# Forgetting attention inside a hybrid block: row products spread over key steps, totals copied by ScalarE, reciprocals by head pairs

## The chip, the cores and the metric

The kernel runs on one core of a Trainium2 chip. The metric is the device time of one execution in microseconds, the median of several runs. In what follows PE is TensorE, DVE is VectorE, ACT is ScalarE, POOL is GpSimd and SP is SyncE.

## The reference

One layer of a hybrid network on 1024 tokens of width 1024. The change lies in the attention group alone; the rest (projection, recurrence, output product, retrieval among 16384 experts) is not touched.

```python
def forgetting_attention(q, k, v, log_f):       # 8 heads of 64
    F = cumsum(log_f, axis=1)
    logits = q k^T * dh**-0.5 + F[query] - F[key]   # key <= query
    p = softmax(logits, axis=-1)
    return p v
```

## The kernel before, in words

The program is a chain of stages: `project`, `recur`, `attend`, `mix_out`, `score`, `experts_up`, `experts_down`. Each stage writes one instruction list for each engine by hand, and every engine works through its list in order; semaphores (`wait_ge`, `then_inc`) tie the lists together. No scheduler moves anything. `attend` (from line 561) is the stage of the change.

`attend` works head by head, `FH` = 8 heads. For each head PE forms the logits twice. First as rows, one query on each partition, to find each query's maximum: `row_logits(h, i)`, twelve pieces (`PIECES`, `ST` = 12), each two products and, for the block on the diagonal, a third with a mask, into one of three PSUM banks (`LOGIT_BANKS`, tile `logits_then_mixed_then_query`, which the profile cuts to `ts_then_mixed_then_query`). The keys of the pieces, numbered 0 to 11, are 128, 256, 384, 512, 512, 128, 512, 256, 512, 384, 512 and 512. DVE reads each bank with a maximum (`top`, line 914, tile `row_tops`), which frees it. When all twelve are read, DVE splits the maxima in a high and a low part (`split_tops`, lines 919 to 926), PE turns them (`turn_tops`, line 740), and DVE writes them as extra rows of the queries (`place_tops`, line 932).

Then the logits come again, keys on the partitions, with the maximum already subtracted: `key_logits(h, i)` (lines 755 to 760), twelve key steps 0 to 11, 512, 384, 256 and 128 queries wide for the first half of the queries, then five of 512, and 384, 256, 128 for the second half. ACT takes the exponential (`exp`, line 850) into a ring of probability buffers, and PE weighs the values (`weigh`, line 775) into `mixed_values`, one PSUM bank for each half. Half of the 128 columns that `weigh` multiplies with are ones, so 64 partitions of `mixed_values` hold a head's output and the other 64 its totals. `finish(h, half)` on DVE takes the reciprocal of the totals (line 945) and multiplies (line 947) into `foxT`, which is the tile `x_proj_then_attention`. Even heads have their output on partitions 0 to 63, odd ones on 64 to 127, so that two heads fill one slice of `foxT`.

The keys and queries of a head are split in a high and a low part two heads ahead: `high(h + 2)` on ACT behind the third exponential (lines 832, 833), `low(h + 2)` on DVE (lines 895, 897), copies on POOL (`copy`). After certain heads ACT squares a slice (`square`), POOL adds the squares, and DVE scales the slice (`gain`, line 904).

The order of PE within head h: key step i, then the weighing of step i-1, and behind step 4 the whole block of twelve row pieces of head h+1. The order of DVE: the second half's finish of head h-1, the twelve readings for head h+1, the split of the tops, the first half's finish of head h, the placing of the tops, the low parts, the gain. A piece waits until DVE has read the piece three places before it:

```python
def logit_bank(n):
    if n >= LOGIT_BANKS:
        pe.wait_ge(logit_read, n - LOGIT_BANKS + 1)
    return n % LOGIT_BANKS
```

## Time and profile before

| What | Value |
|---|---|
| median of three runs | 2778.24 us (2774.32 to 2781.14) |
| the profiled execution, its time | 2773.48 us |
| its span, first to last instruction | 2771.7 us |
| busy over the span: PE, weight loads, DVE, ACT, POOL | 97%, 86%, 84%, 45%, 53% |
| mean granted TensorE clock | 0.989 |
| attention stage, from the first key step to the first output product | 302.86 to 467.06 us |
| key step 4 of head 2 and of head 3, start on PE | 349.60 and 370.10 us |

The times in rows are microseconds from the start of the span. In a timeline a row gives start, length, engine, line, instruction and tiles, and in brackets how long the engine was idle before it and who ended that. The ends of matmuls are modelled and lie over the starts of the next ones, so the spacing of PE's work is read from start to start. In the table by windows an engine's column is its busy time in the stretch, followed by the number of its instructions; the columns are length, PE, weight loads, DVE, ACT, POOL, the granted clock as a share of 2.4 GHz, and DMA.

### The profile page before, as it was taken

How to read it: one execution, taken by the hardware profiler on the slowest of the kernel's cores; microseconds unless marked ns; L12 is line 12 of the kernel's file. 1: busy time of each engine (PE TensorE's matmuls, PEld its weight loads, DVE VectorE, ACT ScalarE, POOL GpSimd, SP SyncE). 2: the span in 40 equal slices, each digit the busy share in tenths (PEclk: the TensorE clock that was granted, in tenths of full speed). 3: DMA queues.
4: the chain of work that ended last, by engine and by line, in shares of the span. 5: the costliest groups of instructions: out<-in, count | busy, mean ns of one | idle time of the engine just before them, and what ended most of it. 6: DMA issues, size and time to landing. Idle time of an engine off the chain costs nothing. (4 is left out here: it accounts for less than half of the span.)

```text
span 2771.7 us, 40166 instructions
## 1 busy us (share of the span) xinstructions
PE 2686.2 (97%) x14987; PEld 2379.1 (86%) x14987; DVE 2326.1 (84%) x4092; ACT 1259.3 (45%) x2551; POOL 1458.9 (53%) x937
## 2 busy tenths in 40 slices
PE   7999899989999999999999999998999999999998
PEld 6777666679999999999999999997888888788887
DVE  4197797449989999888888797777999999999997
ACT  4244443223322224888898888863222222222222
POOL 1022321014248876666676666663657666666662
PEclk9999899999999999999999999999999999999999
DMA  4110101233248886999999999999999999999995
GB/s 119 46 38 23 61 1 34 81 93 101 66 152 299 301 300 228 362 395 379 391 383 397 378 386 397 388 378 369 382 390 376 391 384 391 383 391 385 388 380 219
DMA packets 332131, 762.67 MB, mean 275 GB/s; under 512 B 23248, under 2 KB 158416, under 8 KB 329376
## 3 DMA queue, kind: packets, MB, share of 16 engines
q0 software_dynamic: 111104, 403.02, 38.7%
q1 hardware_dynamic: 220112, 353.67, 35.9%
q10 hardware_dynamic: 720, 3.41, 0.3%
q8 instruction: 119, 1.95, 0.3%
q14 instruction: 76, 0.62, 0.1%
HBM read 667.73 MB, written 92.27 MB: 274 GB/s over the span
## 5 line engine op out<-in xcount | busy, mean ns | idle before, releaser
L2094 POOL DMA_INDIRECT v_rows<-in_peer_v,row_numbers x336 | 539.1, 1604 | 324.8 <-DVE y_rest L2167 176.1
L1729 PE MATMUL expert_pre<-h2T,wq_then_uT_hi 128*128 128x320 f32 x4096 | 670.9, 313 | 15.5 <-ACT wq_then_uT_hi L1763 12.8
L1843 POOL DMA_INDIRECT u_rows<-in_peer_u,row_numbers x384 | 548.3, 1428 | 247.4 <-DVE row_weights L1863 163.1
L1729 PEld LDWEIGHTS expert_pre<-h2T,wq_then_uT_hi 128*128 128x128 f32 x4096 | 610.0, 188 | 18.5 <-issue 18.4
L2224 PE MATMUL expert_out<-v_hi,w_hi 128*128 128x512 f32 x1280 | 501.0, 391 | 14.0 <-DVE w_lo L2145 14.0
L1863 DVE CUSTOM_DVE_ANT_0 u_rows<-u_rows,h_rows_kept 128x1024 f32<-128x1024 f32 x384 | 494.3, 1318 | 21.8 <-DMA u_rows<-in_peer_u,row_numbers 21.1
L2224 PE MATMUL expert_out<-v_lo,w_hi 128*128 128x512 f32 x1280 | 500.3, 391 | 0.0
L2224 PE MATMUL expert_out<-v_hi,w_lo 128*128 128x512 f32 x1280 | 499.9, 391 | 0.0
L1729 PE MATMUL expert_pre<-h2T,wq_then_uT_lo 128*128 128x320 f32 x2048 | 342.5, 309 | 0.6 <-POOL wq_then_uT_lo L1832 0.6
L2167 DVE SCALAR_TENSOR_TENSOR y_rest<-v_rows,row_weights,y_rest 128x1024 f32<-128x1024 f32 x256 | 327.2, 1283 | 17.8 <-DMA v_rows<-in_peer_v,row_numbers 17.4
L1729 PEld LDWEIGHTS expert_pre<-h2T,wq_then_uT_lo 128*128 128x128 f32 x2048 | 310.7, 188 | 1.3 <-POOL wq_then_uT_lo L1832 0.8
L2224 PEld LDWEIGHTS expert_out<-v_hi,w_hi 128*128 128x128 f32 x1280 | 241.5, 189 | 66.6 <-DVE w_lo L2145 16.3
L2224 PEld LDWEIGHTS expert_out<-v_hi,w_lo 128*128 128x128 f32 x1280 | 241.7, 189 | 50.6
L2114 ACT ACTIVATE w_hi<-pick_memory 128x640 fp32r<-128x640 f32 x128 | 94.6, 739 | 418.9 <-DVE pick_memory L2138 411.1
L2224 PEld LDWEIGHTS expert_out<-v_lo,w_hi 128*128 128x128 f32 x1280 | 241.6, 189 | 50.1
L1795 ACT ACTIVATE gated_second_hot<-gated_second_hot,routeT,minus_second_and_gate 128x128 f32<-128x128 f32 x640 | 265.9, 503 | 0.2
L2112 ACT ACTIVATE v_hi<-pick_memory 128x1024 fp32r<-128x1024 f32 x128 | 134.9, 1054 | 219.0 <-PE expert_out L2224 102.5
L1787 ACT ACTIVATE gated_second_hot<-iota,minus_second_and_gate 128x128 f32<-128x128 f32 x640 | 206.0, 409 | 0.0
L1777 ACT ACTIVATE expert_acts<-expert_pre 128x320 f32<-128x320 f32 x256 | 111.5, 436 | 202.4 <-PE expert_pre L1729 170.3
L1763 ACT ACTIVATE wq_then_uT_hi<-wq_then_u 128x1024 fp32r<-128x1024 f32 x127 | 134.9, 1062 | 120.6 <-DMA wq_then_u<-in_peer_u_turned 119.0
L1930 DVE TENSOR_TENSOR wq_then_uT_lo<-wq_then_u,wq_then_uT_hi 128x1024 fp32r<-128x1024 f32 x82 | 100.5, 1225 | 97.8 <-ACT wq_then_uT_hi L1763 91.2
L2151 DVE TENSOR_TENSOR v_lo<-pick_memory,v_hi 128x1024 fp32r<-128x1024 f32 x128 | 156.5, 1222 | 17.6 <-ACT v_hi L2112 17.6
(345 smaller groups left out, 4131.2 us busy)
## 6 DMA issues: line engine op xcount, KB each, us to landing
wq_then_u<-in_peer_u_turned SPq DMA_DIRECT2D x128, 512.0 KB
pick_memory<-in_peer_v SPq DMA_DIRECT2D x128, 512.0 KB
pick_memory<-acts_dram SPq DMA_DIRECT2D x128, 320.0 KB
acts_dram<-expert_acts SPq DMA_DIRECT2D x124, 320.0 KB
pick_memory<-gates_dram SPq DMA_DIRECT2D x31, 1280.0 KB
gates_dram<-pick_memory SPq DMA_DIRECT2D x19, 2048.0 KB
wq_then_u<-in_peer_wq SPq DMA_DIRECT2D x32, 512.0 KB, 4.0
w_in_columns<-in_w_in SPq DMA_DIRECT2D x20, 512.0 KB, 4.0
```

Of the source, the lines that this page charges most:

```text
L1729: last = nc.tensor.matmul(pre[:, (2 * c + half) % 4, 0:WIDTH], part[:, c % 2, k], m.h2T[:, t, k, HALVES[half]], start=n == 0, stop=n == le ...
L1763: A(uhi[:, c % 2], u[c % U_RING], ACT.Copy).then_inc(uhi_done, 1)
L1777: A(act_out[:, c % 2, half * WIDTH:(half + 1) * WIDTH], pre[:, (2 * c + half) % 4, 0:WIDTH], ACT.Gelu_apprx_tanh).then_inc(act_done, 1)
L1787: last = A(second[:, g % SLOTS, j], m.iota[:], ACT.Abs, bias=minus[:, i % 2, 0, first + j:first + j + 1])
L1795: last = A(second[:, g % SLOTS, j], second[:, g % SLOTS, j], ACT.Relu, scale=minus[:, i % 2, 1, first + j:first + j + 1], bias=routeT[:, i ...
L1843: pool.indirect_dma_start(rows[:, k % RING], None, table, bass.IndirectOffsetOnAxis(ap=m.row_of[:, f, slot:slot + 1], axis=0)).then_inc(fe ...
L1863: v.tensor_tensor_reduce(out=rows[:, k % RING], in0=rows[:, k % RING], in1=m.h2_kept[:, f], scale=1.0, scalar=0.0, op0=ALU.mult, op1=ALU.a ...
L2094: pool.indirect_dma_start(rows[:, k % ROW_RING], None, d.peer_v, bass.IndirectOffsetOnAxis(ap=m.row_of[:, f, slot:slot + 1], axis=0)).then ...
L2112: nc.scalar.activation(vhi[:, n % 2, c], vt[x % V_RING], ACT.Copy).then_inc(vhi_done, 1)
L2151: v.tensor_tensor(vlo[:, n % 2, c], vt[x % V_RING], vhi[:, n % 2, c].bitcast(F32), ALU.subtract).then_inc(vlo_done, 1)
L2167: v.scalar_tensor_tensor(out=m.y_of(f), in0=rows[:, k % ROW_RING], scalar=m.row_weight[:, f, slot:slot + 1], in1=m.y_of(f), op0=ALU.mult, ...
L2224: last = nc.tensor.matmul(out[:, bank], a[:, n % 2, c, tokens], e[:, n % 2, c, cols], start=opens and c == 0 and k == 0, stop=closes and c ...
```

## The change

There are three edits, all in `attend`.

1. The twelve row pieces of head h+1 no longer stand in one block behind key step 4. `ROWS_AT` puts 1, 2, 1, 2, 2, 2, 1 and 1 of them behind key steps 0 to 7. The turning of the tops stays behind step 8.
2. For heads 0 to 5 (`PAIRED`) ACT copies each half of `mixed_values` out of PSUM, the totals into `totals` and the output into `foxT` (`keep_fox`: the first half behind the seventh exponential of the same head, the second behind the fourth of the next). The weighing of the next head now waits for these copies instead of DVE's finish. DVE takes one reciprocal and one product over 128 partitions for two heads (`finish_pair`). Heads 6 and 7 keep `finish`. `PROBS` goes from 6 to 5, and the square of the third attention slice moves from head 6 to head 7.
3. DVE's list is reordered: `low(h + 2)` stands before the reading of piece 4, the pair's second half, in even heads, before the reading of piece 6, and the placing of the tops directly behind their split, ahead of the finish.

```diff
-    LOGIT_BANKS, PROBS, SLOTS, HALF0 = 3, 6, 3, 4
-    TURN_AT, FINISH_AT = 8, 0
+    LOGIT_BANKS, PROBS, SLOTS, HALF0 = 3, 5, 3, 4
+    ROWS_AT, PAIRED = (1, 2, 1, 2, 2, 2, 1, 1), FH - 2
+    TURN_AT = 8
...
-        inverse = sb("inverse_totals", [P, HALF])
+        totals = sb("totals_then_inverse", [P, 2, HALF])
...
+        raw_kept = Counted(m.v_kept, PAIRS + 1)
+        raw_through = lambda h, half: 2 * (2 * h + half) + 2
+        fox_through = lambda h, half: 2 * (h // 2) + half + 1 if h < PAIRED else PAIRED + 2 * (h - PAIRED) + half + 1
...
-                 5: [("fox", 1)], 6: [("fox", 2)]}
+                 5: [("fox", 1)], 7: [("fox", 2)]}
...
                     if j == 0:
-                        if h:
-                            pe.wait_ge(fox_done, 2 * h - 1 + half)
+                        if 0 < h <= PAIRED:
+                            raw_kept.wait(pe, raw_through(h - 1, half))
+                        elif h:
+                            pe.wait_ge(fox_done, fox_through(h - 1, half))
                         else:
                             pe.wait_ge(f_kept, 2 * SLOTS)
...
-                        if i == HALF0 and h + 1 < FH:
-                            for j in range(ST):
+                        if i < len(ROWS_AT) and h + 1 < FH:
+                            for j in range(sum(ROWS_AT[:i]), sum(ROWS_AT[:i + 1])):
                                 row_logits(h + 1, j)
...
+                def keep_fox(h, half):
+                    here, there = half_rows(h)
+                    act.wait_ge(weighed, ST * h + (HALF0 if half == 0 else ST))
+                    if h >= 2:
+                        act.wait_ge(fox_done, fox_through(h - 2, half))
+                    A(totals[here, half], mixed[there, half], ACT.Copy).then_inc(raw_kept.semaphore, 1)
+                    A(foxT[here, h // 2, half * HALF:(half + 1) * HALF], mixed[here, half], ACT.Copy
+                      ).then_inc(raw_kept.semaphore, 1)
...
                         exp(h, i)
                         if i == 2 and h >= 1 and h + 2 < FH:
                             high(h + 2)
+                        if i == 3 and 0 < h <= PAIRED:
+                            keep_fox(h - 1, 1)
+                        if i == 6 and h < PAIRED:
+                            keep_fox(h, 0)
                         if i == 4:
                             for kind, c in after.get(h, []):
                                 square(kind, c)
...
+                def finish_pair(p, half):
+                    raw_kept.wait(dve, raw_through(2 * p + 1, half))
+                    v.reciprocal(totals[:, half], totals[:, half]).then_inc(inverse_done, 1)
+                    dve.wait_ge(inverse_done, 2 * p + half + 1)
+                    of = foxT[:, p, half * HALF:(half + 1) * HALF]
+                    v.tensor_tensor(of, of, totals[:, half], ALU.mult).then_inc(fox_done, 1)
+
                 def finish(h, half):
                     dve.wait_ge(weighed, ST * h + (HALF0 if half == 0 else ST))
-                    if 2 * h + half:
-                        dve.wait_ge(fox_done, 2 * h + half)
+                    dve.wait_ge(fox_done, fox_through(h, half) - 1)
                     here, there = half_rows(h)
-                    v.reciprocal(inverse[here], mixed[there, half]).then_inc(inverse_done, 1)
-                    dve.wait_ge(inverse_done, 2 * h + half + 1)
-                    v.tensor_tensor(foxT[here, h // 2, half * HALF:(half + 1) * HALF], mixed[here, half], inverse[here],
-                                    ALU.mult).then_inc(fox_done, 1)
...
                 low(2)
                 for h in range(FH):
+                    if h > PAIRED:
+                        finish(h - 1, 1)
                     for i in range(ST):
-                        if i == FINISH_AT and h:
-                            finish(h - 1, 1)
+                        if i == 4 and h >= 1 and h + 2 < FH:
+                            low(h + 2)
+                        if i == 6 and 0 < h <= PAIRED and h % 2 == 0:
+                            finish_pair(h // 2 - 1, 1)
                         if h + 1 < FH:
                             top(h + 1, i)
                     if h + 1 < FH:
                         split_tops(h + 1)
-                    finish(h, 0)
-                    if h + 1 < FH:
                         place_tops(h + 1)
-                    if h >= 1 and h + 2 < FH:
-                        low(h + 2)
+                    if h >= PAIRED:
+                        finish(h, 0)
+                    elif h % 2:
+                        finish_pair(h // 2, 0)
                     for kind, c in after.get(h, []):
                         gain(kind, c)
                 finish(FH - 1, 1)
```

DVE, head 2, as it was: the finish of head 1's second half, the readings, the split of the tops, the finish of the first half, the placing of the tops, the low parts, the gain.

```order
L945 RECIPROCAL inverse_totals<-mixed_values 64x512 [waits fox_done,values_weighed]
L947 TENSOR_TENSOR x_proj_then_attention<-mixed_values,inverse_totals 64x512 [waits inverse_done_then_fox_lo]
L914 TENSOR_REDUCE row_tops<-logits_then_mixed_then_query 128x1 [waits logit_made,raw_tops_done_then_fox_hi]
L914 TENSOR_REDUCE row_tops<-logits_then_mixed_then_query 128x1 [waits logit_made] x11
L919 TENSOR_TENSOR row_tops<-row_tops 128x4 [waits logit_read]
L924 CAST row_tops_hi_lo<-row_tops 128x8 [waits logit_made,raw_tops_done_then_fox_hi]
L926 TENSOR_TENSOR row_tops_hi_lo<-row_tops,row_tops_hi_lo 128x8 [waits row_tops_done]
L945 RECIPROCAL inverse_totals<-mixed_values 64x512 [waits fox_done,values_weighed]
L947 TENSOR_TENSOR x_proj_then_attention<-mixed_values,inverse_totals 64x512 [waits inverse_done_then_fox_lo]
L932 SCALAR_TENSOR_TENSOR q_hi_and_rows<-logits_then_mixed_then_query,pattern 16x1024 [waits logit_made]
L895 TENSOR_TENSOR k_lo_and_rows<-kT,k_hi_twice 64x1024 [waits logit_read,logit_T_made,qk_hi_done]
L897 TENSOR_TENSOR q_hi_and_lo<-qT,q_hi_and_lo 64x1024
```

The same place now, from the first reading.

```order
L934 TENSOR_REDUCE row_tops<-logits_then_mixed_then_query 128x1 [waits logit_made,raw_tops_done_then_fox_hi]
L934 TENSOR_REDUCE row_tops<-logits_then_mixed_then_query 128x1 [waits logit_made] x3
L915 TENSOR_TENSOR k_lo_and_rows<-kT,k_hi_twice 64x1024 [waits logit_T_made,qk_hi_done]
L917 TENSOR_TENSOR q_hi_and_lo<-qT,q_hi_and_lo 64x1024
L934 TENSOR_REDUCE row_tops<-logits_then_mixed_then_query 128x1 [waits logit_made] x2
L962 RECIPROCAL totals_then_inverse<-totals_then_inverse 128x512 [waits v_kept_then_fox_raw]
L965 TENSOR_TENSOR x_proj_then_attention<-x_proj_then_attention,totals_then_inverse 128x512 [waits inverse_done_then_fox_lo]
L934 TENSOR_REDUCE row_tops<-logits_then_mixed_then_query 128x1 [waits logit_made] x6
```

The low parts have moved from behind the readings to between the fourth and the fifth, and the pair's reciprocal (128 partitions) stands between the sixth and the seventh.

PE, head 2, as it was: key step 4, the weighing of step 3, and the first two of the twelve pieces for head 3, whose wait `logit_read` is the one for a bank.

```order
L755 MATMUL logits_T<-q_hi_and_lo,k_hi_twice 128x512 [waits prob_done]
L757 MATMUL logits_T<-q_hi_and_rows,k_lo_and_rows 128x512
L775 MATMUL mixed_values<-probs_T,values_and_ones 128x128 [waits prob_done]
L729 MATMUL logits_then_mixed_then_query<-k_hi_twice,q_hi_and_lo 128x128 [waits logit_read,qk_lo_done,qk_hi_copied]
L731 MATMUL logits_then_mixed_then_query<-k_lo_and_rows,q_hi_and_rows 128x128
L734 MATMUL logits_then_mixed_then_query<-later_keys,unit 128x128
L729 MATMUL logits_then_mixed_then_query<-k_hi_twice,q_hi_and_lo 128x256 [waits logit_read]
L731 MATMUL logits_then_mixed_then_query<-k_lo_and_rows,q_hi_and_rows 128x256
L734 MATMUL logits_then_mixed_then_query<-later_keys,unit 128x128
```

PE now, head 2: pieces 6 and 7 behind key step 4, then key step 5, the weighing of step 4, and pieces 8 and 9 (of piece 9 the first product).

```order
L734 MATMUL logits_then_mixed_then_query<-k_hi_twice,q_hi_and_lo 128x512 [waits logit_read]
L736 MATMUL logits_then_mixed_then_query<-k_lo_and_rows,q_hi_and_rows 128x512
L734 MATMUL logits_then_mixed_then_query<-k_hi_twice,q_hi_and_lo 128x256 [waits logit_read]
L736 MATMUL logits_then_mixed_then_query<-k_lo_and_rows,q_hi_and_rows 128x256
L739 MATMUL logits_then_mixed_then_query<-later_keys,unit 128x128
L760 MATMUL logits_T<-q_hi_and_lo,k_hi_twice 128x512 [waits prob_done]
L762 MATMUL logits_T<-q_hi_and_rows,k_lo_and_rows 128x512
L782 MATMUL mixed_values<-probs_T,values_and_ones 128x512 [waits prob_done,v_kept_then_fox_raw]
L734 MATMUL logits_then_mixed_then_query<-k_hi_twice,q_hi_and_lo 128x512 [waits logit_read]
L736 MATMUL logits_then_mixed_then_query<-k_lo_and_rows,q_hi_and_rows 128x512
L734 MATMUL logits_then_mixed_then_query<-k_hi_twice,q_hi_and_lo 128x384 [waits logit_read]
```

The block is gone: key steps and weighings stand behind pieces that wait for DVE's readings.

ACT, head 2, as it was, from the split of the next keys and queries on.

```order
L832 ACTIVATE k_hi_twice<-kT 64x1024 [waits logit_T_made]
L833 ACTIVATE q_hi_and_lo<-qT 64x1024
L850 ACTIVATE probs_T<-logits_T 128x128 [waits values_weighed,logit_T_made]
L850 ACTIVATE probs_T<-logits_T 128x512 [waits values_weighed,logit_T_made]
L841 ACTIVATE squares_T<-gateT 128x1024 [waits squares_added]
```

ACT now at the same place.

```order
L839 ACTIVATE k_hi_twice<-kT 64x1024 [waits logit_T_made]
L840 ACTIVATE q_hi_and_lo<-qT 64x1024
L866 ACTIVATE probs_T<-logits_T 128x128 [waits values_weighed,logit_T_made]
L855 ACTIVATE totals_then_inverse<-mixed_values 64x512 [waits values_weighed]
L856 ACTIVATE x_proj_then_attention<-mixed_values 64x512
L866 ACTIVATE probs_T<-logits_T 128x512 [waits values_weighed,logit_T_made]
```

The two copies of the preceding head's second half stand between the fourth and the fifth exponential.

## Rows read from the trace of the kernel before

**Rows 1.** Windows, head 3's period: length, busy by engine, granted clock.
```profile
366.00:387.00 21.00, 19.81 (x92) 13.82 (x92) 19.32 (x24) 8.72 (x15) 4.14 (x4) 1.00 0.00 1
```

**Rows 2.** Timeline of PE, heads 2 and 3: start, length, instruction, [idle before].
```profile
358.05 0.79 PE L755 MATMUL logits_T<-q_hi_and_lo,k_hi_twice 128*128 128x512 f32 x1
...
359.37 0.79 PE L755 MATMUL logits_T<-q_hi_and_lo,k_hi_twice 128*128 128x512 f32 x1
...
366.03 0.48 PE L755 MATMUL logits_T<-q_hi_and_lo,k_hi_twice 128*128 128x512 f32 x1
...
368.76 0.23 PE L760 MATMUL logits_T<-later_keys_T,unit 128*128 128x128 f32 x1
...
370.10 0.59 PE L755 MATMUL logits_T<-q_hi_and_lo,k_hi_twice 128*128 128x512 f32 x1
370.53 0.39 PE L757 MATMUL logits_T<-q_hi_and_rows,k_lo_and_rows 112*128 112x512 f32 x1
371.79 0.49 PE L775 MATMUL mixed_values<-probs_T,values_and_ones 128*128 128x128 f32 x2 [0.87 <-ACT probs_T L850]
372.03 0.31 PE L729 MATMUL ts_then_mixed_then_query<-k_hi_twice,q_hi_and_lo 128*128 128x128 f32 x1
...
375.35 0.39 PE L729 MATMUL ts_then_mixed_then_query<-k_hi_twice,q_hi_and_lo 128*128 128x256 f32 x1
...
375.75 0.45 PE L729 MATMUL ts_then_mixed_then_query<-k_hi_twice,q_hi_and_lo 128*128 128x512 f32 x1
...
376.27 0.44 PE L729 MATMUL ts_then_mixed_then_query<-k_hi_twice,q_hi_and_lo 128*128 128x384 f32 x1
```

**Rows 3.** Timeline of ACT, head 3.
```profile
370.40 1.04 ACT L833 ACTIVATE q_hi_and_lo<-qT 64x1024 fp32r<-64x1024 f32 x1
```

**Rows 4.** Timeline of DVE, heads 2 to 4.
```profile
364.29 1.22 DVE L895 TENSOR_TENSOR k_lo_and_rows<-kT,k_hi_twice 64x1024 fp32r<-64x1024 f32 x1 [0.21 <-DVE q_hi_and_rows L932]
...
366.79 0.76 DVE L904 TENSOR_SCALAR gateT<-gateT,lru_vectors 128x1024 f32<-128x1024 f32 x1
...
372.67 6.15 DVE L914 TENSOR_REDUCE row_tops<-ts_then_mixed_then_query 128x1 f32<-128x128 f32 x12 [1.02 <-PE ts_then_mixed_then_query L734]
...
379.45 3.35 DVE L945 RECIPROCAL inverse_totals<-mixed_values 64x512 f32<-64x512 f32 x1
...
383.62 1.23 DVE L932 SCALAR_TENSOR_TENSOR q_hi_and_rows<-ts_then_mixed_then_query,pattern 16x1024 fp32r<-16x1024 f32 x1
```

**Rows 5.** Waits of PE, 303 to 476 us: total, times, longest.
```profile
PE mixed_values L775 <- ACT probs_T L850: 6.1, 12, 0.9
```

**Rows 6.** Line 729 (row logits): what its loads and products waited for.
```profile
  DVE row_tops L914: 5.2, 21
```

**Rows 7.** Groups by line, 200 to 520 us: busy, mean ns.
```profile
L945 DVE RECIPROCAL inverse_totals<-mixed_values 64x512 f32<-64x512 f32 x16 | 53.7, 3355 | 10.7 <-PE mixed_values L775 10.4
...
L525 DVE RECIPROCAL x_proj_then_attention<-x_proj_then_attention 128x1024 f32<-128x1024 f32 x3 | 19.7, 6555 | 0.1
...
L825 ACT ACTIVATE k_lo_and_rows<-mixed_values 16x512 fp32r<-16x512 f32 x6 | 3.1, 576 | 3.4 <-POOL q_hi_and_rows L647 3.4
```

**Rows 8.** Timeline of PE, head 0: the second key step.
```profile
303.98 0.63 PE L755 MATMUL logits_T<-q_hi_and_lo,k_hi_twice 128*128 128x384 f32 x1
```

**Rows 9.** Timeline of DVE, head 0.
```profile
305.35 1.22 DVE L895 TENSOR_TENSOR k_lo_and_rows<-kT,k_hi_twice 64x1024 fp32r<-64x1024 f32 x1
```

**Rows 10.** Timeline of PE, end of head 6.
```profile
447.64 0.27 PE L740 MATMUL ts_then_mixed_then_query<-ident,row_tops_hi_lo 128*112 128x128 f32 x1
...
452.68 0.67 PE L775 MATMUL mixed_values<-probs_T,values_and_ones 128*128 128x512 f32 x1 [0.33 <-ACT probs_T L850]
```

**Rows 11.** Windows, head 0: busy by engine, then granted clock.
```profile
302.00:303.00 1.00, 0.14 (x1) 0.15 (x1) 0.79 (x2) 0.00 (x0) 0.00 (x0) 0.50 0.00 0
```

**Rows 12.** Timeline of PE, head 6.
```profile
429.84 0.49 PE L755 MATMUL logits_T<-q_hi_and_lo,k_hi_twice 128*128 128x512 f32 x1
...
435.57 0.58 PE L755 MATMUL logits_T<-q_hi_and_lo,k_hi_twice 128*128 128x512 f32 x1
```

11 lines of the change are left out of this document (8 added, 3 removed).

## Prediction

> **What bounds the kernel now.** The change touches one stage, the forgetting attention, about 303 to 467 us. I read the table by windows first. In head 3's period TensorE (PE) shows 19.81 us busy of 21.00 at the full granted clock, VectorE (DVE) 19.32, ScalarE (ACT) 8.72 [rows 1]: two engines are nearly full, so the timeline must say which one ends the period. On PE, in the wide key steps, one step follows the other in 1.32 us (358.05 to 359.37) with no gap shown [rows 2]: PE streams there and sets the pace. Its gaps stand elsewhere. It waits 0.87 us for an exponential before the fourth weighing, at 371.79 [rows 2], because ACT splits the next key and query first (the second copy starts at 370.40 and takes 1.04 [rows 3]); all such waits for probabilities in the stage are 6.1 us, 12 of them [rows 5]. And inside the block of twelve row products the loads wait 21 times, 5.2 us in all, for DVE to read a bank [rows 6]. DVE reads the twelve products back to back (6.15 us) and does its long work, reciprocals of 3.35 us, while PE is in key steps that do not need it [rows 4]. So PE is the bound, and the present order keeps DVE's long instructions away from PE's use of the three logit banks. Those are what a reader should see: who needs DVE, and when.
>
> **The change, part by part.** Each number is microseconds; "piece" is one of the twelve row products of the next head.
>
> *Removed: the gaps above.* Pieces now stand between key steps, so each wait for a probability has work in front of it: up to 6.1 back [rows 5]. Of the bank waits in the block, 0 to 5.2 come back; a load's wait partly lies behind a product still running, so I take 3. Together **-9.1**, between -6.1 and -11.3.
>
> *DVE's work falls.* Twelve reciprocals and products of 64 partitions become six of 128. A reciprocal of 512 elements took 3355 ns on 64 partitions; one of 1024 elements on 128 took 6555, half of which is 3.28 [rows 7], so the time goes by length and a pair costs what one head did. With its product and what lies between, one finish takes 379.45 to 383.62, 4.17 [rows 4]. Six times 4.17 is 25 us of DVE work gone; it is worth nothing by itself, since PE sets the pace. *ACT's copies* are 24 at about 0.58 (a 512-element copy out of PSUM [rows 7]), 14 us in all, on an engine with 12 us free in each head: nothing, as long as a piece stands in front of the weighing that waits. *Five probability buffers instead of six*: an exponential reuses the buffer of the step five before, whose weighing is four steps old: nothing. PE's new wait for the copies has ACT two steps ahead of it: nothing. POOL's copies and the DMA queue keep their order and their causes.
>
> *Moved: the pieces, past DVE's long work.* This is the cost. With three banks, piece n must wait until DVE has read piece n-3, and everything behind it on PE, the key steps too, waits with it.
>
> Term A, the split before piece 4's reading. DVE now does the two subtractions (364.29 to 366.79, 2.50 [rows 4]) between pieces 3 and 4, and they need ACT's second copy, which ends at 371.44 [rows 3], 2.62 after the third key step's last product (368.76 plus 0.06 [rows 2]). So piece 4 is read, and piece 7 may start, 2.62 + 2.50 + 0.51 (a mean reading, 6.15 / 12) + 0.3 for three handovers = 5.9 after that product. What PE has to do until then: from 368.82 to the end of the fifth key step's products (370.53 + 0.23) without the pieces, 1.94; pieces 3, 4 and 6 at 0.52 each (375.75 to 376.27); piece 5 at 0.40 or less (375.35 to 375.75); the 128-wide weighing, 0.24 (371.79 to 372.03) [rows 2]. That is 4.14, so PE waits **1.8**. It happens in heads 1 to 5: **+9.0**, between 6.5 and 11.5 if a wait is 0.5 off.
>
> Term B, the pair's reciprocal, between the readings of pieces 5 and 6 in heads 2, 4 and 6. From the end of reading 5, piece 9 is free after 4.17 + 0.51 + 0.15 = 4.8. Piece 7 has started just before, and PE has only piece 7, a key step of 1.32 and piece 8: 2.24 [rows 2, 4]. It waits 2.6 to 2.7: **+8.0**, between 6.5 and 9.5.
>
> Term C, the tops. The last piece now ends one key step before the tops are turned, where the block ended five before. DVE needs 0.3 to see it, 0.51, and 0.63 for the split of the tops (378.82 to 379.45 [rows 4]), 0.15 back; PE has 1.38. About 0.2 in seven heads: **+1.5**.
>
> Term D, head 0. The first row product of head 1 used to come at the fifth key step; now it follows the first, which ends at 303.98 [rows 8], but the subtractions it needs end where the next ones start, at 305.35 [rows 9]: **+1.5**.
>
> Term E, head 7. Head 6's first finish now stands after the placing of the tops instead of before it. From the turned tops PE reached the first weighing of head 7 in 5.04 with 0.33 of waiting [rows 10], 4.71 of work; DVE now needs 0.3 + 1.23 + 4.17 + 0.2 = 5.9. With the second half behind it: **+1.2**.
>
> Sum: 21.2 - 9.1 = **+12.1**.
>
> *The clock.* While PE waits for head 0's tops it is busy for 0.14 of the microsecond from 302, and the granted clock there is 0.50, that is 1.2 GHz [rows 11]. In head 6, after sixteen one-column products and a short wait, the first four key steps took 5.73 (429.84 to 435.57 [rows 12]) where head 3's took 4.07 (366.03 to 370.10 [rows 2]): a fall of the clock cost 1.66. There are now eight waits of 1.8 to 2.7. None to all of them may do this, 0 to 13; a single 0.87 did not. I take one more fall than before, **+1.7**. The Trainium skill, "TensorE: Matmul & The Clock Gate", Part 1: The HAM clock gate, says the same against this change: the slow clock is the default and only activity releases it; by that rule, if every wait counts, the sum would be the one of the second rival below.
>
> In all +13.8. The profiled execution took 2773.48, so its like would be 2787.3; the three runs' median, 2778.24, stands 4.8 above it, and I forecast against that: **2792.0**. Nothing after the stage starts on its own time, so I let the whole difference through.
>
> **Rivals.** A measurement of this kernel can tell about 0.3%, 8.3 us, from no change.
>
> *Faster: DVE was the bound after all.* For it: 19.32 of 21.00 busy, and DVE loses 4.17 in most heads. If the readings keep up with the pieces, because DVE is early enough that its long work meets fewer than three waiting pieces, only the removed gaps count: 2778.2 - 9.1 = 2769. It decides at a DVE block of about 2.3 us, PE's work from piece 7 to 9. Against it: 4.17 is longer, and PE shows no gap in the wide steps [rows 2]. The Trainium skill, "Perfetto Trace Analysis", Identifying the Most-Contended Engine, speaks for this rival: it ranks TensorE by its weight loads (13.82 here) and VectorE by its busy share, so VectorE would be the one to relieve. Chance 0.12.
>
> *The clock falls at each wait.* Eight times 1.66 on +12.1: +25.4, 2804. For it: the one wait of this size that the trace holds was followed by half clock [rows 11]. Against it: the busy stretches between the waits are longer than there. Chance 0.10.
>
> *Gain and cost meet.* Each of the eight waits is a microsecond shorter than I make it, since DVE's readings run closer or ACT's copy comes earlier relative to PE: +12.1 - 8 = +4, 2782. For it: A and B are differences of long chains. Chance 0.20.
>
> **How the numbers follow.** The forecast has 0.58; its own range, from the ends of A, B, the gaps and the clock, is 2784 to 2800. To hold 8 in 10 the range takes in most of "gain and cost meet" and half of the clock rival: 2776 to 2806; the faster rival stays out. Chances: slower 0.68 (forecast and clock), same 0.20, faster 0.12.
>
> **What would show it.** Right: PE's loads at the row products wait for the maxima some 15 to 20 us in all, once in every head from 1 to 6 and twice in heads 2 and 4; the waits for probabilities fall below 1 us; DVE's busy time drops by about 25; even heads take about 23 to 24, odd ones about 21. Wrong: no wait of over a microsecond at pieces 7 and 9, or a head's period below 20.

## The result, and the profile after

The changed kernel takes **2797.76 us** (median of 6 runs, 2792.6 to 2803.37) against 2775.24 for the kernel before (6 runs beside them, 2771.29 to 2781.14): a ratio of 1.0088 with a 95% interval of 1.0073 to 1.0102, **22.5 us slower**. The forecast was 2792.0 in 2776 to 2806; the sign, the place and the kind of loss came as forecast, the sizes of several terms did not, the clock's above all.

The loss lies in the attention stage. From the first key step to the first output product it took 164.20 before and 187.11 after, +22.91. What follows took between 2301 and 2311 in the twelve traces of this document, with no relation to the stage, so stages and medians need not agree to better than some microseconds. The profiled execution of the changed kernel is one of its longer ones (2803.28). Its six executions have mean granted clocks of 0.982 to 0.987, and the two longest have 0.982 and 0.984, so the falls of the clock described below are probably not equally many in each. The table by windows of that stage, first of the kernel before, then of the changed one, there with head 3's period from its key step 4 to the next head's (length, PE, weight loads, DVE, ACT, POOL, granted clock):

```profile
302.86:467.06 164.20, 158.06 (x711) 110.38 (x712) 137.13 (x163) 62.33 (x114) 29.52 (x22) 0.97 0.00 1
```

```profile
303.66:490.77 187.11, 166.97 (x712) 116.62 (x713) 118.06 (x151) 77.33 (x138) 38.72 (x22) 0.91 0.00 1
381.86:406.41 24.55, 22.24 (x92) 15.73 (x91) 16.02 (x22) 11.24 (x21) 6.16 (x5) 0.86 0.00 0
```

Read three things here. DVE lost 19 us of work, and it bought nothing. PE's time without a product in flight is the length less its busy time: 6.14 before, 20.14 after, **+14.0**. And PE's busy time for the same products grew by **8.9**, while the granted clock fell from 0.97 to 0.91: the same work took longer. The two make up the 22.9. Head 3's row answers to [rows 1]: 24.55 from key step 4 to key step 4 where it was 20.76 (370.10 to 390.86), DVE far from full now, and the clock at 0.86 in place of 1.00.

The waits of PE in the changed kernel, 300 to 500 us (total, times, longest), answer to [rows 5]:

```profile
PE ts_then_mixed_then_query L734 <- DVE row_tops L934: 17.6, 8, 2.5
...
PE ts_then_mixed_then_query L734 <- issue: 1.2, 1, 1.2
PE mixed_values L782 <- DVE x_proj_then_attention L973: 1.2, 1, 1.2
```

The row of [rows 5], waits for probabilities, is gone from PE. In its place stand eight waits at row pieces (line 734) for DVE's maxima, five at piece 7 (2.29 to 2.31 each) and three at piece 9 (1.74, 2.46, 1.89), then head 0's wait for its subtractions, which the profile puts down to "issue", and head 7's for the finish. Head 4 holds one of each kind; its PE timeline (start, length, instruction, in brackets the wait before):

```profile
407.42 0.40 PE L736 MATMUL ts_then_mixed_then_query<-k_lo_and_rows,q_hi_and_rows 80*128 80x512 f32 x1
410.11 0.38 PE L734 MATMUL ts_then_mixed_then_query<-k_hi_twice,q_hi_and_lo 128*128 128x256 f32 x1 [2.29 <-DVE row_tops L934]
...
412.11 0.40 PE L736 MATMUL ts_then_mixed_then_query<-k_lo_and_rows,q_hi_and_rows 80*128 80x512 f32 x1
414.97 0.44 PE L734 MATMUL ts_then_mixed_then_query<-k_hi_twice,q_hi_and_lo 128*128 128x384 f32 x1 [2.46 <-DVE row_tops L934]
```

DVE's timeline of the same stretch (it answers to [rows 4]) shows what PE waited for:

```profile
406.13 1.22 DVE L915 TENSOR_TENSOR k_lo_and_rows<-kT,k_hi_twice 64x1024 fp32r<-64x1024 f32 x1 [0.40 <-ACT q_hi_and_lo L840]
407.38 1.95 DVE L917 TENSOR_TENSOR q_hi_and_lo<-qT,q_hi_and_lo 64x1024 fp32r<-64x1024 f32 x1
409.36 0.89 DVE L934 TENSOR_REDUCE row_tops<-ts_then_mixed_then_query 128x1 f32<-128x512 f32 x2
410.17 3.34 DVE L962 RECIPROCAL totals_then_inverse<-totals_then_inverse 128x512 f32<-128x512 f32 x1
413.54 0.77 DVE L965 TENSOR_TENSOR x_proj_then_attention<-x_proj_then_attention,totals_then_inverse 128x512 f32<-128x512 f32 x1
414.23 2.07 DVE L934 TENSOR_REDUCE row_tops<-ts_then_mixed_then_query 128x1 f32<-128x512 f32 x4
```

Piece 4 is read behind the subtractions, and PE's piece 7 starts at 410.11; piece 6 is read behind the pair's reciprocal and product, and piece 9 starts at 414.97. One row differs from [rows 4]: the second subtraction takes 1.95 (up to 2.06 in other heads), where it took 1.22.

The clock, by windows in head 3 and in head 4 (the column behind POOL's is the granted clock, 1.00 for 2.4 GHz):

```profile
380.00:385.00 5.00, 3.27 (x19) 2.53 (x17) 3.97 (x4) 4.69 (x7) 3.12 (x2) 1.00 0.00 0
385.00:392.00 7.00, 6.42 (x15) 4.65 (x16) 2.99 (x6) 0.85 (x2) 2.90 (x3) 0.51 0.00 0
392.00:397.00 5.00, 5.00 (x20) 3.04 (x19) 2.06 (x6) 2.72 (x5) 0.00 (x0) 1.00 0.00 0
412.00:415.00 3.00, 0.54 (x4) 0.11 (x2) 2.97 (x4) 0.00 (x0) 1.76 (x1) 1.00 0.00 0
415.00:419.00 4.00, 4.00 (x10) 2.59 (x11) 1.31 (x3) 1.78 (x3) 0.00 (x0) 0.59 0.01 4
```

PE is idle at full clock (412 to 415), and about when it works again the clock is at 1.2 GHz, here for 3.4 us, in head 3 for 6.8. Such a stretch is called a fall of the clock from here on. After head 0 there are six of them, behind six of the eight waits: at 337, 361 (6.8), 385 (6.8), 415.5, 436 and 463.5. Of the other two waits, head 2's at piece 9 lies inside the stretch that began at 361, and head 4's at piece 7 passed without a fall. The kernel before had one fall after head 0, at 431.5.

### The profile page after: what moved, and what is told of

It is laid out like the page before. It is cut to its first block and busy times, and to the rows that moved or that the text cites. A ratio compares the mean times of both kernels' runs of the same rounds, so it can differ in the third digit from the quotient of the medians.

```text
span 2801.5 us, 40176 instructions
## 1 busy us (share of the span) xinstructions
PE 2699.3 (96%) x14987; PEld 2386.2 (85%) x14987; DVE 2307.8 (82%) x4080; ACT 1277.2 (46%) x2575; POOL 1479.0 (53%) x937
## 3 DMA queue, kind: packets, MB, share of 16 engines
q8 instruction: 119, 1.95, 0.3%
## 5 line engine op out<-in xcount | busy, mean ns | idle before, releaser
L2124 POOL DMA_INDIRECT v_rows<-in_peer_v,row_numbers x336 | 545.9, 1625 | 321.9 <-DVE y_rest L2197 184.6
L1759 PE MATMUL expert_pre<-h2T,wq_then_uT_hi 128*128 128x320 f32 x4096 | 673.0, 313 | 14.9 <-ACT wq_then_uT_hi L1793 12.5
L1759 PEld LDWEIGHTS expert_pre<-h2T,wq_then_uT_hi 128*128 128x128 f32 x4096 | 612.0, 189 | 17.7 <-issue 17.6
L2254 PE MATMUL expert_out<-v_hi,w_hi 128*128 128x512 f32 x1280 | 501.3, 392 | 16.8 <-DVE w_lo L2175 16.7
L2254 PEld LDWEIGHTS expert_out<-v_hi,w_hi 128*128 128x128 f32 x1280 | 241.2, 188 | 72.8 <-DVE w_lo L2175 22.9
L1747 PE MATMUL spread_ps<-gated_second_hot,first_hot 128*128 128x128 f32 x1280 | 168.5, 274 | 0.0
## 6 DMA issues: line engine op xcount, KB each, us to landing
pick_memory<-in_peer_v SPq DMA_DIRECT2D x128, 512.0 KB, 10.4
pick_memory<-gates_dram SPq DMA_DIRECT2D x31, 1280.0 KB, 17.6
```

The source lines that it names most:

```text
L1747: last = nc.tensor.matmul(spread_ps[:, g % 2, j], first_hot[:, g % SLOTS, j], second[:, g % SLOTS, j], start=True, stop=True)
L1759: last = nc.tensor.matmul(pre[:, (2 * c + half) % 4, 0:WIDTH], part[:, c % 2, k], m.h2T[:, t, k, HALVES[half]], start=n == 0, stop=n == le ...
L2124: pool.indirect_dma_start(rows[:, k % ROW_RING], None, d.peer_v, bass.IndirectOffsetOnAxis(ap=m.row_of[:, f, slot:slot + 1], axis=0)).then ...
L2254: last = nc.tensor.matmul(out[:, bank], a[:, n % 2, c, tokens], e[:, n % 2, c, cols], start=opens and c == 0 and k == 0, stop=closes and c ...
```

## The experiments

The theory: row pieces wait for whatever long work DVE has between two readings, and several of these waits let the clock fall. Rivals: the waits alone cost, the clock nothing of its own; the loss comes from ACT's copies and the longer way to the next weighing; the spread itself costs. The results, in the order of the stage's length; "idle" is length less busy time of the row by windows, the medians and ratios are of the whole kernel against the kernel before, run beside it:

| kernel | stage us | PE busy | PE idle | clock | median us | ratio (95% interval) |
|---|---|---|---|---|---|---|
| before | 164.20 | 158.06 | 6.14 | 0.97 | 2775.24 | |
| changed | 187.11 | 166.97 | 20.14 | 0.91 | 2797.76 | 1.0088 (1.0073 to 1.0102) |
| e8_spread_alone | 186.47 | 166.01 | 20.46 | 0.91 | 2796.04 | one run |
| e5_pool_after | 183.11 | 163.44 | 19.67 | 0.93 | 2792.05 | 1.0079 (1.006 to 1.0098) |
| e3_filler | 176.70 | 169.76 | 6.94 | 0.98 | 2785.96 | 1.0062 (1.0039 to 1.0084) |
| e2_pair_late | 176.62 | 160.59 | 16.03 | 0.95 | 2786.61 | 1.0068 (1.0044 to 1.0091) |
| e1_low_late | 172.71 | 160.60 | 12.11 | 0.94 | 2782.73 | 1.0036 (1.0023 to 1.0049) |
| e6_dve_order | 166.92 | 156.39 | 10.53 | 0.96 | 2777.04 | 1.0011 (1.0002 to 1.0021) |
| e4_copies_and_pairs | 162.94 | 155.98 | 6.96 | 0.99 | 2776.04 | 0.9999 (0.9989 to 1.001) |
| e10_few_without_copies | 159.69 | 156.48 | 3.21 | 0.97 | 2769.25 | 0.9986 (0.9974 to 0.9997) |
| e7_few_early | 157.30 | 154.10 | 3.20 | 0.99 | 2767.87 | 0.9972 (0.9963 to 0.9981) |
| e9_square_later | 157.20 | 155.96 | 1.24 | 0.97 | 2768.71 | 0.998 (0.9968 to 0.9991) |

Beside the experiments the kernel before had medians of 2772.67 (e1, e2, e3, e5), 2775.14 (e4, e6, e7, e8) and 2774.45 (e9, e10). Each stage length is that of one execution. The start of the stage, up to key step 4 of head 0, runs mostly at half clock and took 5.75 in e7, 6.32 in e9 and 6.40 before, so differences below 1 us between stages are not read.

**What a wait costs beside its length: PE given something to do in it.**

```diff
+    FILLERS = {**{(h, 7): 10 for h in range(1, 6)}, **{(h, 9): 10 for h in (2, 4, 6)}}
...
+                    for _ in range(FILLERS.get((h - 1, i), 0)):
+                        nc.tensor.matmul(sums[:, P:HALF], q_both[:, (h - 1) % SLOTS, 0:P], k_twice[:, (h - 1) % SLOTS, P:HALF],
+                                         start=True, stop=True)
                     bank = logit_bank(turn(h, i))
```

> The changed kernel with work added for PE: ten products of 384 columns, some 1.7 us at full clock, that nobody reads, in front of piece 7 in heads 1 to 5 and of piece 9 in heads 2, 4 and 6, where PE waits 1.7 to 2.5 for DVE now. The computation is complete; 80 products are added to it. Theory (the waits let the clock fall, and these falls are about half of the loss): the waits themselves shrink to below 1 because the fillers stand in them, fewer than two of the six stretches at half clock are left, and the stage falls by 6 to 12 to 175 to 181, though PE has 13 us more to do. Rival 'waits only': DVE ends each chain when it did, so the stage stays at 186 to 189 whatever the clock does. Rival 'PE is full, the fillers cost their time': 187 plus up to 13, about 195 to 200.

PE's waits for the maxima, and the windows at three of the places where the changed kernel waited (heads 1, 3 and 4):

```profile
PE ts_then_mixed_then_query L738 <- DVE row_tops L938: 4.2, 7, 0.7
```

```profile
335.00:339.00 4.00, 3.43 (x16) 2.44 (x15) 2.63 (x7) 0.64 (x2) 3.86 (x3) 1.00 0.00 0
379.00:383.00 4.00, 3.43 (x18) 2.83 (x18) 3.85 (x6) 2.07 (x4) 3.87 (x3) 1.00 0.00 0
404.00:408.00 4.00, 3.52 (x16) 2.54 (x15) 3.97 (x3) 0.60 (x1) 2.97 (x2) 1.00 0.00 0
```

No half clock is left after head 0, and the stage is **10.4 shorter with 80 products more**. DVE's list is the same; what was taken away is PE's idle time, and with it the falls. Head by head, from key step 4 to key step 4, the changed kernel is 1.59 to 1.65 longer than e3 in heads 1, 2, 4, 5 and 6 and 2.93 in head 3, 11.0 in all; the start of the stage, longer in e3, takes 0.7 of that back. So the falls cost some 10 us of the 22.9, and the rival that they cost nothing is out.

**Each of the two DVE blocks moved away, alone.** e1:

```diff
-                        if i == 4 and h >= 1 and h + 2 < FH:
-                            low(h + 2)
...
                         place_tops(h + 1)
+                    if h >= 1 and h + 2 < FH:
+                        low(h + 2)
```

e2, which leaves head 6 as it is:

```diff
-                        if i == 6 and 0 < h <= PAIRED and h % 2 == 0:
+                        if i == 6 and h == PAIRED and h % 2 == 0:
                             finish_pair(h // 2 - 1, 1)
...
                         place_tops(h + 1)
+                    if 0 < h < PAIRED and h % 2 == 0:
+                        finish_pair(h // 2 - 1, 1)
```

> The changed kernel with one edit: DVE's two subtractions for head h+2 stand behind the placing of the tops again, not before the reading of piece 4. The stage (first key step to first output product) took 187.1 us in the changed kernel and 164.2 before. Theory (pieces wait for DVE's long instructions, and some of these waits let the clock fall): the five waits of 2.3 at piece 7 are gone, the pair's wait at piece 9 stays at 2 to 2.5 in heads 2, 4 and 6, waits of 1 to 1.6 at the third or fourth piece appear in even heads, because the pair's first half now ends later; waits for the maxima fall from 17.6 to 7 to 11, and two to four of the six stretches at half clock are left: stage 170 to 178. Rival 'waits only' (the clock falls cost nothing of their own): 187.1 minus about 10, that is 176 to 179, with the mean granted clock as low as now. Rival 'copies' (the loss comes from ACT's copies and the longer chain to the next weighing): stage stays at 184 to 188. In all theories the second subtraction takes 1.22 instead of 1.95 if POOL's copies are what slows it, since POOL is done by then.

> The changed kernel with one edit: in heads 2 and 4 the pair's second half (reciprocal and product over 128 partitions) stands behind the placing of the tops, not before the reading of piece 6; in head 6 it stays. Theory: the waits of 1.7 and 2.5 at piece 9 in heads 2 and 4 are gone, the five at piece 7 stay at 2.3, the even heads' periods fall from 25.95 to about 23.3 (less if a clock fall goes with it): waits for the maxima 12 to 14 in all, stage 179 to 184. Rival 'waits only': 182 to 184 and as many stretches at half clock as now. Rival 'copies': stage stays at 185 to 188.

PE's waits for the maxima, e1 first, then e2:

```profile
PE ts_then_mixed_then_query L734 <- DVE row_tops L934: 9.4, 5, 2.4
```

```profile
PE ts_then_mixed_then_query L734 <- DVE row_tops L934: 13.5, 6, 2.3
```

e1: the waits at piece 7 are gone, two of 1.31 stand at the fourth piece of heads 2 and 4, those at piece 9 stay (2.44, 2.44, 1.93), 9.4 in all, with three stretches at half clock. The copies and the pairs are all there and the stage is 14.4 shorter: the rival "copies" is out. e2: the two waits at piece 9 are gone, five of 2.31 to 2.33 stay at piece 7, and the stage is 10.5 shorter, more than expected, because of six waits only three were followed by half clock, those of heads 2, 4 and 5 and not those of heads 1, 3 and 6. Heads 1 and 2 of e2 show that the length of the wait doesn't decide this. PE's timeline there, and the windows behind the two waits:

```profile
336.86 0.38 PE L734 MATMUL ts_then_mixed_then_query<-k_hi_twice,q_hi_and_lo 128*128 128x256 f32 x1 [2.33 <-DVE row_tops L934]
...
358.48 0.38 PE L734 MATMUL ts_then_mixed_then_query<-k_hi_twice,q_hi_and_lo 128*128 128x256 f32 x1 [2.31 <-DVE row_tops L934]
```

```profile
337.00:341.00 4.00, 4.00 (x17) 2.76 (x18) 2.08 (x4) 1.32 (x3) 3.50 (x3) 1.00 0.00 0
...
359.00:363.00 4.00, 4.00 (x11) 2.67 (x11) 1.38 (x4) 0.60 (x1) 3.05 (x2) 0.57 0.00 0
```

The same wait of 2.3 is followed once by 17 products in four microseconds and once by 11. From key step 4 to key step 4, e2's stretches with a fall take 23.24 and 23.22, those without 21.65 and 21.63: **1.6 for one fall**, as the 1.66 read from [rows 2, 12].

**Why the second subtraction takes 1.95 to 2.06.** POOL copies the same head's high parts meanwhile; e5 lets POOL wait until the subtractions are done.

```diff
                     if h:
                         pool.wait_ge(high_done, 2 * h + 2)
+                        if h >= SLOTS:
+                            pool.wait_ge(low_done, 2 * h + 2)
                         pool.tensor_copy(k_twice[there, s], k_twice[here, s].bitcast(F32)).then_inc(copied, 1)
```

> The changed kernel with one added wait: POOL's copies of the high parts for head h+2 start only when DVE's two subtractions for that head are done (they run side by side now). Theory (DVE's second subtraction is slow, 1.95 instead of 1.22, because POOL's copies run at the same time): it takes 1.22 again, the wait at piece 7 falls from 2.31 to 1.5 to 1.8 in heads 1 to 5, waits for the maxima from 17.6 to 13 to 15.5, stage 179 to 184, and POOL's copies take 1.0 instead of 1.9 to 2.0. Rival (the subtraction is slow by where its operands stand, or by PE's and ACT's reading of them): it stays at 1.95 and the stage at 186 to 188.

DVE in head 2 of this run, then POOL:

```profile
354.88 1.22 DVE L919 TENSOR_TENSOR q_hi_and_lo<-qT,q_hi_and_lo 64x1024 fp32r<-64x1024 f32 x1
...
356.94 3.34 DVE L964 RECIPROCAL totals_then_inverse<-totals_then_inverse 128x512 f32<-128x512 f32 x1
360.31 2.15 DVE L967 TENSOR_TENSOR x_proj_then_attention<-x_proj_then_attention,totals_then_inverse 128x512 f32<-128x512 f32 x1
```

```profile
356.26 1.03 POOL L662 CAST k_hi_twice<-k_hi_twice 64x1024 fp32r<-64x1024 f32 x1 [15.05 <-DVE q_hi_and_lo L919]
...
359.57 2.34 POOL L676 TENSOR_TENSOR squares_summed<-squares_summed,squares_T 128x1024 f32<-128x1024 f32 x1
```

The subtraction is back at 1.22, POOL's copy at 1.03, and the waits at piece 7 fall to 1.46 to 1.58. But POOL, now later, adds its squares just as DVE multiplies, the product takes 2.15 (0.77 in the changed kernel), and piece 9 waits 3.82 and 3.84 in heads 2 and 4 where it waited 1.74 and 2.46. The waits stay at 17.1 (13 to 15.5 expected): the collision was moved, not removed. The stage's 183.1 lay in the expected range without the waits doing what was expected.

**The spread alone, the copies and pairs alone.** e8 is the kernel before with `ROWS_AT` of the change and nothing else. e4 keeps the copies, the pairs and the five buffers, with the block of twelve behind step 4 and DVE's long work around the placing of the tops (the counts that others wait on follow this order):

```diff
-    ROWS_AT, PAIRED = (1, 2, 1, 2, 2, 2, 1, 1), FH - 2
+    ROWS_AT, PAIRED = (0, 0, 0, 0, 12), FH - 2
...
                         split_tops(h + 1)
+                    if h >= PAIRED:
+                        finish(h, 0)
+                    if h + 1 < FH:
                         place_tops(h + 1)
+                    if h >= 1 and h + 2 < FH:
+                        low(h + 2)
+                    if 0 < h <= PAIRED and h % 2 == 0:
+                        finish_pair(h // 2 - 1, 1)
+                    if h < PAIRED and h % 2:
+                        finish_pair(h // 2, 0)
```

> The kernel before with one edit: the pieces spread over eight key steps as the change does; DVE's list, the finishes and six probability buffers as before. Theory (pieces wait for DVE's long work wherever it falls between two readings): in every head the first piece waits for the subtractions at the end of the head before (about 2.7), the fourth piece for the second half's finish, and the next head's first step for the tops behind a finish (1.9): waits of some 25 to 30 in all, with the clock falling in most heads: stage 190 to 206, slower than the changed kernel. Rival 'the spread itself is harmless or a gain': 157 to 166.

> ACT's copies, the reciprocals for two heads and five probability buffers are kept; the twelve row pieces stand in one block behind key step 4 as before, and DVE does its long work (split of the next keys and queries, a pair's halves, head 6's first finish) where it did, around the placing of the tops, out of the way of the readings. Theory (PE sets the pace; what DVE is spared is worth nothing): stage 163 to 166 (164.2 before), though DVE is busy for some 20 us less than before; about one wait of 0.9 for a probability in each of heads 1 to 5 is left; half clock only where it was before. Rival 'DVE was the bound': stage 150 to 158. Rival 'copies' (ACT's copies hold PE up): 168 to 180.

e8: 186.5, as slow as the whole change, in one run; a little below the expected range. PE waits for the tops at the start of a head (line 756) and for the subtractions at a head's first piece (line 730, "issue"), 20.8 together, of which head 0's 1.4 at line 756 stands ahead of the stage in every kernel:

```profile
PE logits_T L756 <- DVEq L939: 10.9, 7, 1.6
PE ts_then_mixed_then_query L730 <- issue: 9.9, 6, 1.9
```

The change's order of DVE's list bought nothing over this: the waits went from the ends of the heads into them. e4, the stage and then PE's waits for probabilities:

```profile
302.74:465.68 162.94, 155.98 (x711) 109.25 (x712) 112.39 (x151) 76.36 (x138) 29.53 (x22) 0.99 0.00 1
```

```profile
PE mixed_values L783 <- ACT probs_T L867: 6.0, 12, 0.9
```

DVE is busy for 24.7 less than before, the waits for probabilities are still there, and the stage is 1.3 shorter. The fall in head 6, which this run doesn't have, is worth more than that: from head 5's key step 4 to head 6's it takes 22.60, where the kernel before took 24.21. So PE sets the pace in the order before, as the prediction read it. The copies, too, cost nothing that shows.

**Only DVE's order altered, then the pieces as well.** e6 keeps the change's spread and puts `low` before the reading of piece 9 and the pair's halves behind the placing of the tops, as e4 does. e7 adds:

```diff
-    ROWS_AT, PAIRED = (1, 2, 1, 2, 2, 2, 1, 1), FH - 2
+    ROWS_AT, ROWS_FIRST, PAIRED = (1, 1, 1, 2, 7), (0, 0, 0, 0, 12), FH - 2
...
+                        rows = ROWS_AT if h else ROWS_FIRST
```

> The changed kernel with the pieces spread as it spreads them (1, 2, 1, 2, 2, 2, 1, 1) and only DVE's order altered: the two subtractions stand before the reading of piece 9, the pair's second half behind the placing of the tops, head 6's first finish ahead of the placing and ahead of the last pair's second half. Theory (the loss came from where DVE's long work stood, not from the spread): no wait of over 1 us for the maxima from head 1 on; the subtractions take 1.22, since POOL is done by then; the periods of heads 1 to 5 are 19.1 to 19.7; waits of 1.9 and 3 at the start of head 7 and its first weighing, with at most one fall of the clock: stage 160 to 167. Rival 'the spread itself costs' (two more switches of product on PE for each piece): 170 to 180. Rival 'copies': above 175.

> As the run before it, but with few pieces early: 1, 1, 1, 2 and 7 behind key steps 0 to 4, and in head 0 all twelve behind step 4. Theory: pieces stand in front of every weighing that waited for an exponential, DVE finds the pieces read in time to split the tops early, and nothing long of DVE's stands among the first nine readings: periods of heads 1 to 4 of 19.1 to 19.5 against 20.6 before, head 0 without its wait for the subtractions, one wait of 1.4 at head 7's first weighing; stage 156 to 161, whole kernel 3 to 8 us faster than before. Rival 'the gaps do not come back' (something else ends the steps once these waits are gone): 163 to 166, no faster.

PE's waits in e6 (of the first row 2.3, and of the second 1.4, stand ahead of the stage, in head 0):

```profile
PE ts_then_mixed_then_query L746 <- DVE row_tops_hi_lo L947: 7.0, 5, 2.3
PE logits_T L761 <- DVEq L959: 3.0, 2, 1.6
PE mixed_values L783 <- DVE x_proj_then_attention L974: 2.7, 1, 2.7
PE ts_then_mixed_then_query L735 <- issue: 1.2, 1, 1.2
```

e6: no piece waits for a maximum any more, and 20.2 of the change's 22.9 are gone with nothing of the spread undone: the loss was where DVE's long work stood. What was not expected: waits of 1.1 to 1.2 for the tops in heads 1, 2, 4 and 5, and two falls where at most one was. e7 is the first kernel faster than the one before, 6.9 in the stage, 7.3 by the medians. Heads 1, 2, 4 and 5 still wait 0.4 to 0.6 for the tops; head 3 doesn't. DVE in head 2, and POOL:

```profile
353.07 3.20 DVE L917 TENSOR_TENSOR k_lo_and_rows<-kT,k_hi_twice 64x1024 fp32r<-64x1024 f32 x1
356.30 1.22 DVE L919 TENSOR_TENSOR q_hi_and_lo<-qT,q_hi_and_lo 64x1024 fp32r<-64x1024 f32 x1
```

```profile
352.81 2.38 POOL L675 TENSOR_TENSOR squares_summed<-squares_summed,squares_T 128x1024 f32<-128x1024 f32 x1
```

POOL again. e9 moves ACT's square, and with it POOL's sum, three steps later:

```diff
-                        if i == 4:
+                        if i == (7 if h + 1 < FH else 4):
                             for kind, c in after.get(h, []):
                                 square(kind, c)
```

> The run with few pieces early (stage 157.3), with one edit: ACT's square of a finished slice stands behind the eighth exponential of heads 0 to 6, not behind the fifth, so that POOL's sum of the squares (2.38) no longer starts beside DVE's subtractions, of which the first took 3.20 in head 2 there. Theory (a two-operand DVE instruction on SBUF waits out or shares POOL's work): the first subtraction takes 1.2 in every head, the waits of 0.4 to 0.6 for the tops in heads 1, 2, 4 and 5 go, their periods fall from 19.7 to 19.9 to 19.1 to 19.3; stage 154 to 156. Rival (the subtraction is slow by where it stands, not by POOL): it stays above 1.8 in most heads, stage 157 to 158.

```profile
353.41 1.21 DVE L917 TENSOR_TENSOR k_lo_and_rows<-kT,k_hi_twice 64x1024 fp32r<-64x1024 f32 x1
```

All 7 of these subtractions take 1.22 (mean 1216 ns; 2428 in e7), the waits for the tops are gone, and from key step 4 to key step 4, between heads 1 and 5, it takes 19.10 to 19.28, as expected. The stage is not shorter all the same. Most of it was lost in head 6: by windows, 424 to 428 us, e7 first, then e9:

```profile
424.00:428.00 4.00, 4.00 (x23) 3.00 (x23) 1.99 (x4) 1.54 (x4) 0.00 (x0) 1.00 0.00 0
```

```profile
424.00:428.00 4.00, 4.00 (x13) 2.59 (x11) 0.52 (x2) 0.94 (x3) 0.00 (x0) 0.57 0.00 0
```

After head 5's one-column products (line 714) the clock fell in e9, in e10 and in the kernel before, and not in e7 or e4. Of some 2 us won on waits, 1.6 went into this fall, 3.4 us at half clock, and 0.6 into the start of the stage, which no edit touched.

**The better spread without the copies.** e10 is the kernel before with e7's `ROWS_AT` and `ROWS_FIRST` alone.

> The kernel before with one edit: few pieces early, 1, 1, 1, 2 and 7 behind key steps 0 to 4 and twelve behind step 4 in head 0, as in the last run; no copies, no pairs, DVE's list as before. It tells whether ACT's copies and the pairs are worth anything once the pieces are well placed. Theory (with the gaps on PE gone, DVE's 19.3 in each head becomes the bound, and the pieces and the subtractions wait for it): periods of 20.7 to 21.2, short waits of 0.8 to 1 at the first and the fourth piece of each head, stage 162 to 167. Rival 'the copies are worth nothing': periods of 19.1 to 19.9, stage 156 to 159.

PE's waits for the maxima:

```profile
PE ts_then_mixed_then_query L730 <- DVE row_tops L916: 2.5, 4, 0.7
```

It missed the range on the good side: from key step 4 to key step 4, between heads 1 and 5, it takes 20.03 to 20.29, with a wait of 0.56 to 0.69 at the fourth piece of four of them, between the theory and the rival. In this order DVE does begin to hold PE up, and the copies with the pairs, and the order of DVE's list that goes with them, are worth 2.4 of the stage (157.30 against 159.69), no more. Of this, 1.8 lies between heads 1 and 5; e10 also has a fall in head 6 that e7 hasn't. The intervals of e7 and e10 overlap, so this stands on one trace of each.

## Why the prediction came out as it did

*What bounds the kernel.* PE, as read: in e4 24.7 us less of DVE's work brought 1.3, and the savings were worth something only once PE's gaps were closed (2.4, e7 against e10). The Trainium skill, "Perfetto Trace Analysis", Identifying the Most-Contended Engine, would have had VectorE relieved first, as the engine with the highest share of busy time; for this order the measurement decides against it.

*Removed gaps, -9.1.* The waits for probabilities are gone from PE, 6.1. The 3 for the bank waits in the block is not borne out: the loads at the pieces waited 5.2 at 21 places before, they wait 24.1 at 19 places in the changed kernel, the eight long waits among them, and in e7, which has no long ones, 4.2 at 15. These waits lie beside running products, so what they cost can't be read.

*Term A, +9.0.* Measured 11.5: five waits of 2.3 where 1.8 was worked out. The duration was the wrong part: 1.22 for the second subtraction was read in a place where POOL was silent [rows 4], and here POOL copied beside it. With POOL held back (e5) the wait was 1.46 to 1.58. The 0.1 for a handover between engines stands in none of the prediction's rows; in head 4 ACT's copy ends at 406.10 and DVE's subtraction starts at 406.13.

*Term B, +8.0.* Measured 6.1. In head 4, at full clock, 2.46 for the 2.6 to 2.7 forecast; in head 2 PE came to piece 9 at half clock, so later, and waited 1.74; head 6, with no subtractions ahead of it, had 1.89.

*Terms C, D, E, +1.5, +1.5, +1.2.* No product of PE waits for the tops (C was 0); D measured 1.24, E 1.16. The costs come to 20.0 where 21.2 was forecast. With the waits for probabilities off, PE's idle time grew by 14.0, and the prediction's own terms, without the bank waits, give 15.1.

*The clock, +1.7.* **This is the term that was mis-sized.** "I take one more fall than before": five more came, two of them twice as long. The argument against more was that a single wait of 0.87 had not done it; that said nothing of waits of 1.8 to 2.7. The trace of the kernel before held more of those than the one that the prediction counts: ahead of the stage PE waited 1.69, 2.02 and 2.48 before 285.65, 288.81 and 301.18, and the clock stood at half from 288.25 to 298.5 and from 301.75 to 308.75. At length times (1 - clock), half clock took 4.9 us from PE before and 16.8 after; part of the 11.9 between them fell into waits. Against e3 the six falls cost 11.0, against e4 the one of the kernel before cost 1.6, so the term measures 9.4 where 1.7 stood; PE's busy time, which grew by 8.9, says the same. The mechanism was named, and its price for one fall was right (1.66 forecast, 1.6 in e2), but not that one stretch can be twice as long (2.93 in head 3). The Trainium skill ("TensorE: Matmul & The Clock Gate", Part 1: The HAM clock gate) calls the slow clock the default, which activity releases, and this spoke for the second rival; of the eight waits here six were followed by a fall, so the trace bears it out in part.

*The total.* In the stage the second rival (+25.4) came nearer to +22.9 than the forecast (+13.8) did. The time stayed in the range, and just within the forecast's own 2784 to 2800, because both leave room for more falls than the sum takes, not because the sum was right. Luck is in it as well: the forecast stands on a median of three runs, 2778.24, where six gave 2775.24; from there the sum would have said 2789.0, and 2797.76 was measured. Without the falls, in e3, the stage is 12.5 longer than before, close to the +12.1 ahead of the clock's term, but this too is partly errors that cancel: A was 2.5 too small, B and C 3.4 too large, the 3 for the bank waits doesn't show, and the kernel before has a fall that e3 hasn't.

*The signs.* Eight waits stood in the heads that were named, and the waits for probabilities were gone. The products waited 17.6, within 15 to 20; the loads, of which the sign spoke, 24.1. DVE's busy time fell by 19.1, not 25: five second subtractions took 4.0 more beside POOL, and the rest is probably the readings, which take 0.69 each where they stand apart and 0.51 back to back; with the block kept and POOL out of the way (e4) it fell by 24.7. Heads 2 and 4 took 25.95 and 25.96 and heads 1, 3 and 5 23.26, 24.55 and 25.09, where 23 to 24 and 21 were written; without the falls (e3) heads 1 to 4 took 21.61, 24.34, 21.62 and 24.34.

*The faster rival* decided on the readings keeping up with the pieces. They didn't: eight waits stood where it wanted none. e7 is that rival made true, and it gave -6.9 where the rival had -9.1.

*Still open:* which wait brings the clock down. Waits of 2.3 did and didn't, in the same run (e2) at places alike, and head 6 fell or not from kernel to kernel. With the waits filled (e3) there is no fall after head 0, and none in e4 and e7, where no wait there is longer than 0.93; but e9, e10 and the kernel before have one in head 6 with no long wait ahead of it.

## What to carry to other kernels

When one engine sets the pace and another frees its buffers, ask of every long instruction of the second what stands in the first one's queue behind the buffer it delays; taking work off the second was worth nothing here while its remaining work stood between two readings. Price a wait on TensorE as its length and a chance of a fall of the clock, 1.6 us each here and 2.9 once, and see whether filler work in the wait makes the kernel faster: here it did, and every fall after head 0 was gone. A duration read in one place holds in another only if the neighbours are the same, POOL's above all.

## What the runs showed of the hardware

DVE's instructions with two operands in SBUF and POOL's took turns where they met, and the one that came second lost nearly all that was left of the other. In e7 POOL's sum ran from 352.81 to 355.19 and DVE's subtraction, begun at 353.07, ended at 356.27, 1.08 after it, for a length of 1.22 alone. In e5 the product ended 0.55 after POOL's sum (0.69 alone). In the changed kernel POOL's first copy took 2.02 instead of 1.03, as DVE was ahead of it, and DVE's second subtraction, behind that copy, 1.95. A reciprocal, with one operand, ran at 3.34 beside POOL's copies in e5, as it does alone (3.35). The Trainium skill, "SBUF — State Buffer", Who interferes with whom, says that DVE and GpSimd share a pair of ports under an exclusive lock, and that a DVE instruction with two inputs in SBUF contends there with a GpSimd instruction that reads SBUF. The trace agrees: in these cases the second instruction ended its own length, less 0.14 us, after the first one's end.
